# Gate and up tiles of an FFN: 512- and 256-column matmuls in turn, in place of eight and eight

## The chip, the cores and the metric

The kernel runs on one core of a Trainium2 chip. The metric is the device time of one execution in microseconds, the median of several runs.

## The reference

One hybrid decoder layer on x of 256 tokens by 1024, all in float32:

```
x = x + 0.5 * (silu(rms(x) @ w1) * (rms(x) @ w3)) @ w2      # FFN 0, 1024 -> 2816 -> 1024
h = rms(x);  q, k, v, z, xBC, dt = split(h @ w_in)
x = x + concat(rms(attention(q, k, v)), ssd(z, xBC, dt)) @ w_out
x = x + 0.5 * (silu(rms(x) @ w1') * (rms(x) @ w3')) @ w2'   # FFN 1
out = rms(x)
```

Only the two products with w1 ("gate") and w3 ("up") inside the two FFNs matter here.

## The kernel before

Every engine has its program written out by hand, and semaphores order them. Float32 products are made from parts that TensorE multiplies in one pass: a number is kept as a high part and a low part (`w_hi`, `w_lo`, `hT_hi`, `hT_lo`), and a product is high x high + high x low + low x high. ScalarE makes the high parts of the weights (L724), VectorE the low ones (L1286), from what the DMA queue brought into `raw`. VectorE's instruction raises `half_ready`, so a tile that has waited for `half_ready` has both parts.

An FFN's 2816 hidden columns are 22 blocks of 128, two to a pair, 11 pairs. Pair 0 is done in another layout and pairs 1 and 10 with three 256-column matmuls for each row block (L1946 to L1948). Pairs 2 to 9 are done in a loop over i (`wide_step`), in both FFNs: 16 loop steps. A loop step makes four tiles, gate and up for the even and for the odd block of the pair. Each tile (`wide_gate_or_up`) sums over KD = 8 row blocks k of 128 into one PSUM bank (`GU_BANK`) of 128 x 512:

- The 512-column matmul of row block k (L2093) has the high part of the weights as the stationary operand and streams `hT_both`: 256 columns of the high part of the activations and 256 of the low part. The left half of the bank gets high x high, the right half high x low.
- The 256-column matmul of row block k (L2096) has the low part of the weights as the stationary operand and streams the 256 high columns onto the right half.

Each of these matmuls has a weight load (LDWEIGHTS) of its own ahead of it, since no two in a row share the stationary operand. When the last is done, ScalarE copies the bank to SBUF (`copy_halves`, L909) and raises `halves_copied`, on which the next tile waits, as the bank is the same. VectorE adds the halves (L1536), ScalarE takes the silu (L915), VectorE the product (L1542).

Between the tiles TensorE works at the down product of the pair before, cut up by hand into pieces of 5, 5, 5 and 6 matmuls of 512 columns (`down_piece`, L2119). So its order in a loop step is: tile, piece, tile, piece, tile, piece, tile, piece.

Between the FFNs lies the mixer. There, and in pairs 1 and 10, the three products of one row block come from three lines in turn (L1946, L1947, L1948, in `three`), with 512 or 256 columns each; `dt_product` (L2238, L2240) has 256-column matmuls whose stationary operand is only 48 and 16 columns wide.

Of the kernel before, what the change touches and what calls it, by code (L numbers as in the profile page):

```python
# [18 lines left out]
SEQ, D, F = 256, 1024, 2816  # L19
TT = SEQ // P  # L20
KD = D // P
# [47 lines left out]
GU_BANK = 3  # L69
# [30 lines left out]
def build(nc, x_in, w1s, w3s, w2s, norms, w_in, conv_w, conv_b, dt_bias, A_log, D_skip,  # L100
# [4 lines left out]
    with ExitStack() as ctx:  # L105
        def sb(name, shape, dtype=f32):
            return ctx.enter_context(nc.sbuf_tensor(name, shape, dtype))
# [10 lines left out]
        hT_both = sb("hT_both", [P, 12, 2, SEQ], f32r)  # L118
        hT_hi, hT_lo = (hT_both[:, :, j, :] for j in range(2))
# [74 lines left out]
        bank = ctx.enter_context(nc.psum_tensor("bank", [P, 8, 512], f32))  # L194
# [167 lines left out]
        def ffn_half(n, i, odd, kind):  # L362

            r = raw[:, (FFN_UNIT0[n] + kind) % RAW_SLOTS, :]
            return 4 * i + (FFN_HALF0[n] + 2 * odd + kind), FFN_SLOT[n][first_even(n, i, odd) + kind], cols_half(r, odd)
# [1577 lines left out]
        def _(pe):  # L1943
# [9 lines left out]
            def w_cols(slot, k):  # L1953
                return tuple(w[:, slot, k * P:(k + 1) * P] for w in (w_hi, w_lo))
# [131 lines left out]
            def wide_gate_or_up(n, i, odd, kind):  # L2086

                h, slot, _ = ffn_half(n, i, odd, kind)
                pe.wait_ge(half_ready, h + 1)
                if odd or kind:  # L2090
                    pe.wait_ge(halves_copied, 2 * wide_tile(n, i, odd) + kind)
                for k in range(KD):
                    pe.matmul(bank[:, GU_BANK, :], w_cols(slot, k)[0], hT_both[:, k, :, :].rearrange("p j l -> p (j l)"),  # L2093
                              start=k == 0, stop=k == KD - 1, skip_group_check=True)
                for k in range(KD):
                    last = pe.matmul(bank[:, GU_BANK, SEQ:], w_cols(slot, k)[1], hT_hi[:, k, :], start=False,  # L2096
                                     stop=k == KD - 1, skip_group_check=True)
                last.then_inc(up_done if kind else gate_done, 1)

# [28 lines left out]
            def wide_step(n, i):  # L2128

                first = 0  # L2130
                for (odd, kind), count in zip(((0, 0), (0, 1), (1, 0), (1, 1)), DOWN_PARTS):
                    wide_gate_or_up(n, i, odd, kind)
                    down_piece(n, i - 1, first, count)
                    first += count
                pe.wait_ge(halves_copied, 2 * wide_tile(n, i, 1) + 2)
# [390 lines left out]
def wide_tile(n, i, odd):  # L2526

    return 2 * i + (2 * (LAST_PAIR - WIDE_FROM) * n - 2 * WIDE_FROM + odd)
# [79 lines left out]
```

## Time and profile before

| what | value |
|---|---|
| runs | 534.89, 535.09, 535.3 us; median 535.09 |
| profiled execution, span of its instructions | 533.5 us |
| TensorE matmul busy | 524.2 us, 98% |
| weight loads busy | 456.2 us, 86% |
| VectorE, ScalarE busy | 451.9 us (85%), 375.6 us (70%) |
| DMA | 99.68 MB, mean 187 GB/s |

The span goes from the first to the last instruction of the one execution that was profiled. Of that execution the profile has no time beside the span; the median of the timed runs lies 1.6 us above it, which is what a run has around its instructions. The busy times of the engines overlap. Matmuls are pipelined: one starts while the one ahead still drains, so the durations of the records overlap too, and a busy TensorE isn't one at its peak.

### The profile page before, as it was taken

The page shows a single profiled execution, that of the slowest core. Times are in us where ns is not written, and L with a number is a line of the kernel's source. Part 1 is how long each engine was busy: PE and PEld are TensorE (multiplying, and loading weights), DVE is VectorE, ACT ScalarE, POOL GpSimd, SP SyncE. Part 2 cuts the span into 40 slices and gives each one's busy share as a digit, 9 for nine tenths or more (in the row PEclk, how much of TensorE's full clock was granted, in tenths as well). Part 3 has the DMA queues.
Part 4 walks back from the last instruction along what each step waited for, and adds up shares of the span by engine and source line. Part 5 has one row for each costly group of instructions (what it writes and reads, how often), then busy time and mean ns, then how long its engine had stood idle before and what let it go on. Part 6 is the DMA issues. An engine that isn't in the chain of part 4 may idle for free.

```text
span 533.5 us, 8948 instructions
## 1 busy us (share of the span) xinstructions
PE 524.2 (98%) x3085; PEld 456.2 (86%) x3085; DVE 451.9 (85%) x717; ACT 375.6 (70%) x639; POOL 60.6 (11%) x102
## 2 busy tenths in 40 slices
PE   8999999999999999999999999999999999999995
PEld 6998888888889879998888788899888888888894
DVE  6898999999999884877788756779899999999975
ACT  6866677667677574767997864676577776776754
POOL 1002000000000300442532102000000000000015
PEclk9999999999999999999999999999999999999999
DMA  9877656587565546567635254427655676555602
GB/s 266 313 237 246 181 177 213 177 255 236 177 215 179 178 115 208 161 214 250 238 118 199 79 165 152 158 80 238 215 186 169 218 236 218 173 167 168 219 2 79
DMA packets 69965, 99.68 MB, mean 187 GB/s; under 512 B 1941, under 2 KB 55393, under 8 KB 69938
## 3 DMA queue, kind: packets, MB, share of 16 engines
q1 hardware_dynamic: 68336, 94.48, 54.7%
q0 software_dynamic: 1456, 4.59, 2.6%
q8 instruction: 15, 0.25, 0.2%
q10 hardware_dynamic: 146, 0.27, 0.1%
q14 instruction: 12, 0.10, 0.1%
HBM read 98.27 MB, written 1.06 MB: 186 GB/s over the span
## 4 chain that ended last, share of the span: by engine, by line
PE 87%; ACT 5%; DMA 3%; DVE 2%; issue 1%; SPq 1%; POOL 0%; POOLq 0%; ACTq 0%; DVEq 0%
PE bank L2093 22%; PE bank L2119 15%; PE bank L1946 12%; PE bank L2096 11%; PE bank L1948 11%; PE bank L1947 11%; DMA raw<-in_w_in 2%; ACT decay L1110 1%; ACT w_hi L724 1%; PE bank L2199 1%; DMA x<-in_x 1%; SPq L448 1%; ACT xbc L1128 1%; PE bank L2388 1%; DVE w_lo L1286 0%
## 5 line engine op out<-in xcount | busy, mean ns | idle before, releaser
L1286 DVE TENSOR_TENSOR w_lo<-raw,w_hi 128x1024 fp32r<-128x1024 f32 x126 | 153.8, 1224 | 30.6 <-ACT w_hi L724 30.2
L724 ACT ACTIVATE w_hi<-raw 128x1024 fp32r<-128x1024 f32 x126 | 130.5, 1052 | 14.3 <-PE bank L1948 10.2
L2093 PE MATMUL bank<-hT_both,w_hi 128*128 128x512 f32 x512 | 127.7, 391 | 0.1
L2093 PEld LDWEIGHTS bank<-hT_both,w_hi 128*128 128x128 f32 x512 | 93.8, 188 | 22.5 <-issue 3.1
L2096 PEld LDWEIGHTS bank<-hT_both,w_lo 128*128 128x128 f32 x512 | 69.8, 190 | 5.1
L2096 PE MATMUL bank<-hT_both,w_lo 128*128 128x256 f32 x512 | 71.4, 282 | 0.0
L909 ACT ACTIVATE conv_acc<-bank 128x512 f32<-128x512 f32 x64 | 38.4, 599 | 42.4 <-PE bank L2096 42.4
L1946 PE MATMUL bank<-w_hi,hT_both 128*128 128x512 f32 (+1 forms) x176 | 66.0, 375 | 1.3 <-DVE hT_both L1381 0.9
L1946 PE MATMUL bank<-hT_both,w_hi 128*128 128x256 f32 x224 | 63.8, 285 | 0.0
L1948 PE MATMUL bank<-w_hi,hT_both 128*128 128x512 f32 (+1 forms) x176 | 63.6, 361 | 0.0
L1947 PE MATMUL bank<-w_lo,hT_both 128*128 128x512 f32 (+1 forms) x176 | 63.5, 361 | 0.0
L1948 PE MATMUL bank<-hT_both,w_lo 128*128 128x256 f32 x224 | 63.4, 283 | 0.0
L1947 PE MATMUL bank<-hT_both,w_hi 128*128 128x256 f32 x224 | 63.4, 283 | 0.0
L1946 PEld LDWEIGHTS bank<-hT_both,w_hi 128*128 128x128 f32 x224 | 42.9, 192 | 0.5 <-issue 0.2
L1947 PEld LDWEIGHTS bank<-hT_both,w_hi 128*128 128x128 f32 x224 | 43.0, 192 | 0.2
L1948 PEld LDWEIGHTS bank<-hT_both,w_lo 128*128 128x128 f32 x224 | 43.0, 192 | 0.0
L1459 DVE TENSOR_TENSOR sums_lo<-x_tok,sums_hi 128x1536 fp32r<-128x1536 f32 x20 | 35.1, 1756 | 7.4 <-ACT sums_hi L863 7.4
L1946 PEld LDWEIGHTS bank<-w_hi,hT_both 128*128 128x128 f32 x176 | 33.3, 189 | 7.7 <-issue 1.6
L1948 PEld LDWEIGHTS bank<-w_hi,hT_both 128*128 128x128 f32 x176 | 33.2, 189 | 5.2
L1947 PEld LDWEIGHTS bank<-w_lo,hT_both 128*128 128x128 f32 x176 | 33.3, 189 | 4.6 <-issue 0.2
L915 ACT ACTIVATE conv_acc<-conv_acc 128x256 f32<-128x256 f32 x32 | 13.4, 418 | 30.7 <-DVE conv_acc L1536 30.7
L863 ACT ACTIVATE sums_hi<-x_tok 128x1536 fp32r<-128x1536 f32 x20 | 29.6, 1481 | 0.0
(308 smaller groups left out, 962.1 us busy)
## 6 DMA issues: line engine op xcount, KB each, us to landing
raw<-in_ffn_w SPq DMA_DIRECT2D x54, 1024.0 KB, 5.4
raw<-in_w_in SPq DMA_DIRECT2D x16, 1024.0 KB, 5.6
kv_tok<-in_ffn_w SPq DMA_DIRECT2D x10, 1024.0 KB, 6.0
raw<-in_w_out SPq DMA_DIRECT2D x6, 1024.0 KB, 4.9
x<-in_x SPq DMA_DIRECT2D x4, 256.0 KB, 3.9
kv_tok<-in_ffn_w SPq DMA_DIRECT2D x4, 256.0 KB, 5.0
z_silu<-in_ffn_w SPq DMA_DIRECT2D x4, 256.0 KB, 5.4
norm_w<-cs_heads POOLq DMA_DIRECT2D x2, 512.0 KB, 6.0
```

What stands on the lines that cost most here:

```text
L724: act.activation(by_tile(dst) if columns else dst, src, ACT.Copy).then_inc(hi_ready, 1)
L863: act.activation(sums_hi[:, :, :], w2_sum[:, 0:3, :], ACT.Copy).then_inc(sums_hi_ready, 1)
L909: act.activation(halves[:, kind, :, :].rearrange("p j l -> p (j l)"), bank[:, GU_BANK, :], ACT.Copy).then_inc(halves_copied, 1)
L915: act.activation(silu_g, silu_g, ACT.Silu).then_inc(silu_ready, 1)
L1286: dve.tensor_tensor(lo, src, hi, ALU.subtract).then_inc(half_ready, 1)
L1459: dve.tensor_tensor(sums_lo[:, :, :], w2_sum[:, 0:3, :], sums_hi[:, :, :].bitcast(f32), ALU.subtract).then_inc(sums_ready, 1)
L1946: pe.matmul(dst, lhs[0], rhs[0], start=start, stop=False, skip_group_check=True)
L1947: pe.matmul(dst, lhs[0], rhs[1], start=False, stop=False, skip_group_check=True)
L1948: return pe.matmul(dst, lhs[1], rhs[0], start=False, stop=stop, skip_group_check=True)
L2093: pe.matmul(bank[:, GU_BANK, :], w_cols(slot, k)[0], hT_both[:, k, :, :].rearrange("p j l -> p (j l)"), start=k == 0, stop=k == KD - 1, sk ...
L2096: last = pe.matmul(bank[:, GU_BANK, SEQ:], w_cols(slot, k)[1], hT_hi[:, k, :], start=False, stop=k == KD - 1, skip_group_check=True)
L2119: last = pe.matmul(bank[:, P_BANK[j], :], lhs[k // 2], rhs[k % 2], start=start and k == 0, stop=stop and k == 2 and j in (1, 5, 6, 7), ski ...
```

## The change

In `wide_gate_or_up` the two loops over the row blocks are made one. The 256-column matmul of row block k follows the 512-column one of the same row block. All operands, the flags and the semaphore raised by the last matmul are as they were; the sums into the right half of the bank are made in another order.

```diff
@@ wide_gate_or_up(n, i, odd, kind)
                 for k in range(KD):
-                    pe.matmul(bank[:, GU_BANK, :], w_cols(slot, k)[0], hT_both[:, k, :, :].rearrange("p j l -> p (j l)"),
+                    hi, lo = w_cols(slot, k)
+                    pe.matmul(bank[:, GU_BANK, :], hi, hT_both[:, k, :, :].rearrange("p j l -> p (j l)"),
                               start=k == 0, stop=k == KD - 1, skip_group_check=True)
-                for k in range(KD):
-                    last = pe.matmul(bank[:, GU_BANK, SEQ:], w_cols(slot, k)[1], hT_hi[:, k, :], start=False,
+                    last = pe.matmul(bank[:, GU_BANK, SEQ:], lo, hT_hi[:, k, :], start=False,
                                      stop=k == KD - 1, skip_group_check=True)
                 last.then_inc(up_done if kind else gate_done, 1)
```

## Rows read from the trace of the kernel before

**Rows 1.** The page: busy us by engine, and TensorE's granted clock in 40 slices.

```profile
PE 524.2 (98%) x3085; PEld 456.2 (86%) x3085; DVE 451.9 (85%) x717; ACT 375.6 (70%) x639; POOL 60.6 (11%) x102
...
PEclk9999999999999999999999999999999999999999
```

**Rows 2.** Groups by line: count, busy us, mean ns of one, idle before.

```profile
L2093 PE MATMUL bank<-hT_both,w_hi 128*128 128x512 f32 x512 | 127.7, 391 | 0.1
...
L2096 PE MATMUL bank<-hT_both,w_lo 128*128 128x256 f32 x512 | 71.4, 282 | 0.0
...
L909 ACT ACTIVATE conv_acc<-bank 128x512 f32<-128x512 f32 x64 | 38.4, 599 | 42.4 <-PE bank L2096 42.4
```

**Rows 3.** Two stretches inside the loops: busy us by engine, clock, DMA.

```profile
36.00:168.00 132.00, 132.00 (x704) 112.35 (x703) 123.08 (x180) 94.24 (x138) 5.58 (x9) 1.00 0.65 208
374.00:506.00 132.00, 131.93 (x701) 111.97 (x700) 121.61 (x178) 93.66 (x138) 0.00 (x0) 1.00 0.60 197
```

**Rows 4.** The chain of waits from 90 us: start us, us, what.

```profile
100.10 1.81 PE bank L2093 x8
101.91 0.95 PE bank L2096 x8
...
107.06 1.16 PE bank L2119 x5
```

**Rows 5.** Timeline: TensorE from 512 columns to 256, with weight loads (PEld).

```profile
176.52 0.39 PE L1948 MATMUL bank<-sums_hi,asum_lo 128*128 128x512 f32 x1
...
176.75 0.28 PE L1946 MATMUL bank<-hT_both,w_hi 128*128 128x256 f32 x1
176.75 0.19 PEld L1947 LDWEIGHTS bank<-hT_both,w_hi 128*128 128x128 f32 x1
176.86 0.28 PE L1947 MATMUL bank<-hT_both,w_hi 128*128 128x256 f32 x1
...
176.98 0.28 PE L1948 MATMUL bank<-hT_both,w_lo 128*128 128x256 f32 x1
...
177.10 0.28 PE L1946 MATMUL bank<-hT_both,w_hi 128*128 128x256 f32 x1
```

**Rows 6.** Timeline: TensorE from 256 columns to 512, matmuls alone.

```profile
182.38 0.28 PE L1948 MATMUL bank<-hT_both,w_lo 128*128 128x256 f32 x1
182.50 0.40 PE L1946 MATMUL bank<-w_hi,gu_hi 128*128 128x512 f32 x1
182.73 0.40 PE L1947 MATMUL bank<-w_lo,gu_hi 128*128 128x512 f32 x1
182.97 0.39 PE L1948 MATMUL bank<-w_hi,gu_lo 128*128 128x512 f32 x1
183.20 0.40 PE L1946 MATMUL bank<-w_hi,gu_hi 128*128 128x512 f32 x1
183.43 0.39 PE L1947 MATMUL bank<-w_lo,gu_hi 128*128 128x512 f32 x1
183.66 0.39 PE L1948 MATMUL bank<-w_hi,gu_lo 128*128 128x512 f32 x1
```

**Rows 7.** Timeline: first of the 16 narrow-weight matmuls, and the matmul after them.

```profile
203.77 0.28 PE L2238 MATMUL bank<-hT_both,wdt_parts 128*48 128x256 f32 x1
...
205.65 0.28 PE L1946 MATMUL bank<-hT_both,w_hi 128*128 128x256 f32 x1
```

**Rows 8.** Timeline: the copy of the bank after a tile.

```profile
102.90 0.60 ACT L909 ACTIVATE conv_acc<-bank 128x512 f32<-128x512 f32 x1 [0.29 <-PE bank L2096]
```

**Rows 9.** Line L2093: idle time of its engine ahead of it, us and times.

```profile
  issue: 3.1, 15
```

## The prediction

> **What bounds the kernel now.** First the page's busy shares and the clock line [rows 1]: TensorE is busy for 524.2 of 533.5 us, and the granted clock stands at 9 tenths or more in all 40 slices, so all is at the upper of its two levels (2.4 GHz) and no edit here can gain from the clock. Then the groups by line [rows 2]: the 512-column matmuls of L2093 and the 256-column ones of L2096, 512 of each, are the two that change sides. Their mean durations (391 and 282 ns) are no costs: a matmul is pipelined, and what it costs is the distance from its start to the next start. Then the two stretches of loop steps [rows 3]: VectorE works 123.08 of 132 us and ScalarE 94.24, while PE has no idle time, so inside the loops the end is set by TensorE alone, and whatever a tile costs more or less is passed on. The chain of waits says the same and gives the distances [rows 4]: eight matmuls of L2093 in 1.81 us, eight of L2096 in 0.95 us, then a down piece. One 512 and one 256 together cost (1.81 + 0.95) / 8 = 345 ns.
>
> **What the change removes and adds.** No instruction is added or removed: 64 tiles (2 FFNs, 8 pairs, 4 tiles), in each the same 8 + 8 matmuls and 16 weight loads. Only the neighbours change. In a tile of before there are 7 steps 512 to 512, one 512 to 256, 7 steps 256 to 256, and one from 256 to the piece. After, there are 8 steps 512 to 256 and 8 from 256 to 512 (7 in the tile, one to the piece). So I need the step of a matmul by what stands ahead of it.
>
> Where each matmul has a line of its own the timeline shows single starts. After a long run of 512s [rows 5]: 512 to 256 is 176.75 - 176.52 = 0.23 us; the first 256 lasts 0.11 us (176.75 to 176.86), the next 0.12, 0.12. A run of 256s stays at 0.12. The chain's 0.95 for eight [rows 4] less 7 x 0.120 leaves 0.11 for the first; I write 113 ns, which with the seven makes 953. After a long run of 256s [rows 6]: five 512s last 0.23, 0.24, 0.23, 0.23, 0.23 us, together 183.66 - 182.50 = 1.16 us, or 232 ns each; only then come steps as in L2093 (1.81 / 8 = 226 to 227 ns). So there are two conditions of the stream: a quick one (227 and 113 ns) and a slow one (232 and 120 ns). One or two 256s end the quick one, and five 512s bring it back. Before, each tile comes to L2093 just behind the five or six 512s of a piece, hence in the quick condition, and all eight 512s profit; the slow one is paid by the 256s and the five matmuls of the piece.
>
> Why a 256 leaves it is seen in part: a weight load starts only when the matmul ahead of it has started (load at 176.75 beside the matmul at 176.75, [rows 5]), and the matmul that needs it follows 0.11 to 0.12 us later, no more than the 256 columns last. But it isn't the load's length alone: the 16 matmuls of 256 columns whose weights are 48 and 16 columns wide take 205.65 - 203.77 = 1.88 us, 117.5 ns each [rows 7]. A short matmul by itself leaves the stream slow.
>
> The Trainium skill ("TensorE: Matmul & The Clock Gate", Back-to-back issue gap) has the isolated step as N / 2.4 + 2.5 ns, an estimate of 215.7 + 109.2 = 324.9 ns a pair in any order, so by that rule the sum would be 0. The rows are 20 ns a pair above it, and show that a step hangs on its neighbours; I go by the rows.
>
> **The sum.** With 512 and 256 in turn there are never five 512s in a row inside a tile. I take it that the stream stays slow: 232 + 120 = 352 ns a pair. The first pair still comes from a piece, in the quick condition: 227 + 113, 12 ns less. A tile: 8 x 352 - 12 = 2,804 ns. Before, by the same rows: 8 x 227 + 953 = 2,769. That is +35 ns a tile, and 64 x 35 = +2.2 us. The down pieces begin in the slow condition as now: 0.
>
> Bounds of the unknown step, by the nearest rows. Above: every 512 at 235 (the slowest two of [rows 6], 182.97 - 182.50 = 0.47) and every 256 at 120: 8 x 355 - 2,769 = +71 ns, +4.5 us. Below: every 512 at 227 and every 256 at 113: 8 x 340 - 2,769 = -49 ns, -3.1 us, and the piece behind it is at once quick (1.16 us becomes 5 x 227 = 1.135): -25 ns, -1.6 us more; together -4.7 us. I take the upper half, since the slow steps are what the rows show for a 512 that comes after 256s and not after four other 512s.
>
> What costs nothing: the wait for the weights of a tile (half_ready) is counted after the low half is written, so w_lo is there at the tile's start, though it is now wanted 0.2 us in and not 1.8 us. The tile still ends with its 256 of k = 7, whose semaphore lets ScalarE copy the bank (0.29 us of idle ahead of the copy at 102.90, [rows 8]); the copy takes 599 ns [rows 2] beneath a piece of 1.16 us, and the next tile waits for nothing. If that cover went, 64 x some 0.6 us would show; but nothing in it is moved. VectorE and ScalarE, 9 and 38 us below the stretch [rows 3], stay under TensorE even if that gets 3% quicker. The accumulation into one bank is no new distance: a 256 rewrites columns written 256 columns earlier, as in the run of L2096 at 120 ns. The idle time ahead of the first matmul of a tile, 3.1 us in 15 places [rows 9], belongs to the step of the loop and stays.
>
> The profiled span is 533.5 us, the median of the runs 535.09: 1.6 us lie around the span. I add the difference to the median: 535.09 + 2.2 = 537.3.
>
> **The rivals.** (A) Faster. What the run of 256s lacks is a little lead, and each 512 gives it back: a 512 has over 100 ns of slack for the next load, and the first 256 behind one costs 113 [rows 5]. If one 512 is enough, every pair is 227 + 113 = 340: -3.1 us, and 0 to -1.6 us in the pieces; I put it at -4.0, 531.1 us. It decides if the 512 behind a 256 takes under about 231 ns while the 256 stays at 113. The Trainium skill (same page, "What happens when you issue a matmul", step 1) tells of weight loads pulled ahead of running matmuls, and by it long and short steps would even out as in this rival. Against it: loads here start with the matmul ahead and no sooner, and five 512s are needed for recovery, though each has the same slack [rows 6].
> (B) No change. Only the direct neighbour counts: 113 for each 256 (it has a 512 ahead), 233 for each 512 (it has a 256 ahead): 8 x 346 - 2,769 = -1 ns a tile, -0.1 us, 535.0. The loss on one side pays the gain on the other.
> (C) My forecast, slow throughout: 537.3.
> (D) The order does nothing, as the engine evens it out to 345 a pair: same number as B, and counted with it. Something outside the pair (a wait on w_lo or on the copy) is worth little chance.
>
> **How the numbers follow.** C 0.45, A 0.31, B and D 0.20, others 0.04. A change of 0.2% (1.07 us, or 2.1 ns a pair) is about what a measurement of this kernel can tell from none. C lies above it except in its lowest part, A below, B within. A's own spread is 530.4 to 533.5, C's 536.2 to 539.6. With both signs open the range takes most of both: 531.0 to 538.7 leaves out a quarter or so of A and the top of C and the others. C's own range is 536.2 to 538.7.
>
> **What the profile would show.** If C is right: starts of L2093 and L2096 in turn, about 232 ns from a 512 to its 256 and 120 ns back; a tile of gate or up 2.80 us long in the chain where it is now 2.76; the pieces 1.16 us as before; PE busy without idle; VectorE's busy time unchanged. If A is right: 227 and 113, 2.72 us, and the first matmuls of a piece at 227. If B: 233 and 113. The forecast is wrong if the five-matmul recovery is something of long 256 runs only (whatever builds up over eight or more of them), and a single 256 leaves the stream quick; all of the trace's 512s behind 256s come behind at least eight of them, so it can't tell.

## The result and the profile after

| | before | changed |
|---|---|---|
| median of 9 runs | 535.37 us (534.89 to 535.66) | 536.91 us (536.37 to 537.68) |
| span of the profiled execution | 533.5 us | 535.5 us |

The ratio is 1.0029, with a 95% interval of 1.0021 to 1.0038: the changed kernel is slower by 1.5 us, and the span of the profiled execution is 2.0 us longer. The forecast was +2.2.

First the busy times and the clock, on the page of the changed kernel, against [rows 1]:

```profile
PE 526.9 (98%) x3085; PEld 457.1 (85%) x3085; DVE 451.3 (84%) x717; ACT 375.2 (70%) x639; POOL 60.8 (11%) x102
...
PEclk9999999999999999999999999999999999999999
```

TensorE has the same 3085 matmuls and 2.7 us more of busy time; the row of the clock is as it was, at the upper of its two levels. Then its groups by line, against [rows 2] (the 512-column line is now L2094):

```profile
L2094 PE MATMUL bank<-hT_both,w_hi 128*128 128x512 f32 x512 | 182.9, 397 | 0.2 <-DVE q_tok L1531 0.2
...
L2096 PE MATMUL bank<-hT_both,w_lo 128*128 128x256 f32 x512 | 143.5, 280 | 0.0
...
L909 ACT ACTIVATE conv_acc<-bank 128x512 f32<-128x512 f32 x64 | 38.4, 599 | 44.4 <-PE bank L2096 44.4
```

The busy times of 182.9 and 143.5 can't be set against the 127.7 and 71.4 of before: records of the two lines now overlap each other. What can be read is that a 512 lasts 397 ns in place of 391, that there is still no idle time worth the name, and that the copy of L909 is the same 599 ns. TensorE has one new wait in the loops, of 0.2 us (L2094 in the page above). But for that the loss isn't a wait. It is in the steps from start to start. The timeline of the changed kernel, TensorE's matmuls alone, a tile of the odd block's up product (fourth in its loop step):

```profile
100.42 0.40 PE L2094 MATMUL bank<-hT_both,w_hi 128*128 128x512 f32 x1
100.65 0.28 PE L2096 MATMUL bank<-hT_both,w_lo 128*128 128x256 f32 x1
100.77 0.39 PE L2094 MATMUL bank<-hT_both,w_hi 128*128 128x512 f32 x1
...
101.46 0.40 PE L2094 MATMUL bank<-hT_both,w_hi 128*128 128x512 f32 x1
101.70 0.28 PE L2096 MATMUL bank<-hT_both,w_lo 128*128 128x256 f32 x1
101.82 0.40 PE L2094 MATMUL bank<-hT_both,w_hi 128*128 128x512 f32 x1
102.06 0.28 PE L2096 MATMUL bank<-hT_both,w_lo 128*128 128x256 f32 x1
102.17 0.40 PE L2094 MATMUL bank<-hT_both,w_hi 128*128 128x512 f32 x1
...
103.23 0.40 PE L2119 MATMUL bank<-sums_hi,asum_hi 128*128 128x512 f32 x1
```

The tile takes 103.23 - 100.42 = 2.81 us, 351 ns a pair, and its 512s step at 0.23 to 0.24 us. It isn't so in each tile. A third one of a loop step:

```profile
112.61 0.40 PE L2094 MATMUL bank<-hT_both,w_hi 128*128 128x512 f32 x1
112.84 0.28 PE L2096 MATMUL bank<-hT_both,w_lo 128*128 128x256 f32 x1
112.96 0.39 PE L2094 MATMUL bank<-hT_both,w_hi 128*128 128x512 f32 x1
...
115.38 0.39 PE L2119 MATMUL bank<-sums_lo,asum_hi 128*128 128x512 f32 x1
```

Here it is 2.77 us, 347 a pair. Taken from the starts of all 64 tiles, mean ns by place in the loop step, and what the steps settle to:

| tile of the step | before | changed | difference | steps of the changed tile (512, 256, ...), ns |
|---|---|---|---|---|
| first | 2819 | 2839 | +20 | 235 114 232 118 241 120, repeated |
| second | 2768 | 2813 | +45 | the same |
| third | 2789 | 2783 | -6 | 230 117, repeated |
| fourth | 2766 | 2813 | +47 | the same six as the first |

The last column has what most tiles of a place do. By the single tile, 46 of the 64 settle to 353 ns a pair and 18 to 347: of the first tiles 14 and 2, of the second 15 and 1, of the third 1 and 15, of the fourth 16 and none.

The mean is 2786 before and 2812 after: +26 ns, times 64 = +1.7 us. The pieces of five take 1162 in place of 1167 ns, those of six 1391 in place of 1387: 48 x -5 + 16 x 4 = -0.2 us. That makes +1.5 us, as much as the medians differ. It is read from one profiled execution of each kernel, and these two are 2.0 us apart in span; the other 0.5 us lies ahead of the first loop and between the loops, where the program wasn't changed.

### The profile page after: what moved, and what is told of

Same layout as the page of the kernel before. It is cut to its first block, busy times and chain, and to the rows that moved or that the text cites. A ratio compares the mean times of both kernels' runs of the same rounds, so it can differ in the third digit from the quotient of the medians.

```text
span 535.5 us, 8948 instructions
## 1 busy us (share of the span) xinstructions
PE 526.9 (98%) x3085; PEld 457.1 (85%) x3085; DVE 451.3 (84%) x717; ACT 375.2 (70%) x639; POOL 60.8 (11%) x102
## 4 chain that ended last, share of the span: by engine, by line
PE 87%; ACT 5%; DMA 3%; DVE 2%; issue 1%; POOL 1%; POOLq 0%; DVEq 0%; ACTq 0%
PE bank L2094 22%; PE bank L2119 15%; PE bank L2096 11%; PE bank L1946 11%; PE bank L1948 11%; PE bank L1947 11%; DMA z_silu<-cs_heads 2%; PE bank L2199 1%; ACT decay L1110 1%; ACT w_hi L724 1%; DMA cs_heads<-csT 1%; PE bank L2223 1%; ACT xbc L1128 1%; PE bank L2388 1%; ACT w_hi L733 0%
## 5 line engine op out<-in xcount | busy, mean ns | idle before, releaser
L2094 PE MATMUL bank<-hT_both,w_hi 128*128 128x512 f32 x512 | 182.9, 397 | 0.2 <-DVE q_tok L1531 0.2
L2096 PE MATMUL bank<-hT_both,w_lo 128*128 128x256 f32 x512 | 143.5, 280 | 0.0
L2094 PEld LDWEIGHTS bank<-hT_both,w_hi 128*128 128x128 f32 x512 | 96.1, 188 | 25.5 <-issue 3.1
L2096 PEld LDWEIGHTS bank<-hT_both,w_lo 128*128 128x128 f32 x512 | 96.7, 189 | 1.4
L909 ACT ACTIVATE conv_acc<-bank 128x512 f32<-128x512 f32 x64 | 38.4, 599 | 44.4 <-PE bank L2096 44.4
L1948 PE MATMUL bank<-hT_both,w_lo 128*128 128x256 f32 x224 | 63.4, 283 | 0.0
L1946 PEld LDWEIGHTS bank<-hT_both,w_hi 128*128 128x128 f32 x224 | 42.9, 192 | 0.5 <-issue 0.2
L1947 PEld LDWEIGHTS bank<-hT_both,w_hi 128*128 128x128 f32 x224 | 43.0, 192 | 0.2
L1948 PEld LDWEIGHTS bank<-hT_both,w_lo 128*128 128x128 f32 x224 | 42.9, 192 | 0.0
```

The source lines that it names most:

```text
L909: act.activation(halves[:, kind, :, :].rearrange("p j l -> p (j l)"), bank[:, GU_BANK, :], ACT.Copy).then_inc(halves_copied, 1)
L1946: pe.matmul(dst, lhs[0], rhs[0], start=start, stop=False, skip_group_check=True)
L1947: pe.matmul(dst, lhs[0], rhs[1], start=False, stop=False, skip_group_check=True)
L1948: return pe.matmul(dst, lhs[1], rhs[0], start=False, stop=stop, skip_group_check=True)
L2094: pe.matmul(bank[:, GU_BANK, :], hi, hT_both[:, k, :, :].rearrange("p j l -> p (j l)"), start=k == 0, stop=k == KD - 1, skip_group_check=True)
L2096: last = pe.matmul(bank[:, GU_BANK, SEQ:], lo, hT_hi[:, k, :], start=False, stop=k == KD - 1, skip_group_check=True)
```

## The experiments

In the edits below `...` stands for arguments that are as they were.

**Does a single 256 spoil the stream?** The trace of before had 512s only behind long runs of 256s. So one 256 is put between two groups of four 512s, and two kernels have groups of two and of four; a fourth has the changed order with the 256s added to the other half of the bank.

```diff
 # one_apart (the order of the tile's matmuls; low = the 256-column one)
+for k, low in [(k, 0) for k in range(4)] + [(0, 1)] + [(k, 0) for k in range(4, KD)] + [(k, 1) for k in range(1, KD)]:
 # twos and fours, with g = 2 and g = 4
+for k, low in [(s + j, low) for s in range(0, KD, g) for low in (0, 1) for j in range(g)]:
 # left_half, on the changed kernel
-pe.matmul(bank[:, GU_BANK, SEQ:], lo, hT_hi[:, k, :], ...)
+pe.matmul(bank[:, GU_BANK, 0:SEQ], lo, hT_hi[:, k, :], ...)
```

Expected of one apart:

> One 256-column matmul is put behind the fourth 512, the other seven stay behind the eighth. Slow-stream theory: the single 256 steps at 113 ns, and the four 512s behind it at 233, 236, 228, 233: +20 ns a tile, +1.0 to 1.3 us. Neighbour theory: 234, 227, 227, 227 behind it and the 256 itself at 113: 0 to +0.3 us. If a single 256 leaves the stream quick: 227 four times, 0 or slightly faster than before.

The timeline of that kernel, a fourth tile of a loop step (L2098 is the 512, L2095 the 256; the view puts neighbours of one line into one row):

```profile
99.73 1.07 PE L2098 MATMUL bank<-hT_both,w_hi 128*128 128x512 f32 x4
100.64 0.28 PE L2095 MATMUL bank<-hT_both,w_lo 128*128 128x256 f32 x1
100.75 1.09 PE L2098 MATMUL bank<-hT_both,w_hi 128*128 128x512 f32 x4
101.68 0.99 PE L2095 MATMUL bank<-hT_both,w_lo 128*128 128x256 f32 x7
102.51 0.39 PE L2121 MATMUL bank<-sums_hi,asum_hi 128*128 128x512 f32 x1
```

The four 512s ahead take 100.64 - 99.73 = 0.91 us, the four behind the single 256 take 0.93; medians over the 64 tiles are 227 (231 for the first) and 232, 235, 228, 232 ns. The single 256 itself steps at 113. A single 256 does leave the stream slow, and the slowness lasts over the four (the third, at 228, is near the quick step): the neighbour theory (234, then 227) falls, and so does "only long runs do it". The seven 256s that follow cost 117 to 120 and not 120 throughout, which I had not expected and which pays for a part: the tile's mean is 2793 ns, +7. The time was 535.7 against 535.37, ratio 1.0008 (0.9999 to 1.0017): under the +1.0 to 1.3 us that I had put on it.

> The tile goes 512 512 256 256, four times. Slow-stream theory (a single 256-column matmul leaves the stream slow, and five or so 512s in a row are needed to end that): both 512s of a group step at about 233 to 235 ns, the 256s at 117 to 120, tile 2.81 to 2.82 us as in the changed kernel, time +1.5 us against the kernel before. Neighbour theory (only the matmul directly ahead counts): the first 512 of a group 234, the second 227, the 256s 117 and 120, tile 2.79 us, time about +0.5 us or less.

In groups of two the 512s step at 233 to 235 (the second one of the first group at 229, of the third at 231), as the slow-stream theory has it, and in no group is the second at 227. But the 256s step at 113 to 119, the tile takes 2796 ns and not 2.81 to 2.82 us, and the piece of six, behind the fourth tile, is quick (1370 against 1387). Time 535.65, ratio 1.0005 (0.9996 to 1.0014): the 512s stepped as the slow-stream theory expected, but the time, +0.3 us, is where the neighbour theory had put it.

> The tile goes four 512s, four 256s, four 512s, four 256s. Slow-stream theory: first four 512s 227 ns (they come from a down piece), the second four 233, 236, 228, 233, tile about 2.79 us against 2.77 in the middle of the tiles of before: +20 ns a tile, +1.0 to 1.3 us. Neighbour theory: second four 234, 227, 227, 227, tile 2.77 us, +0.1 us.

Medians: the second four 512s 233, 236, 228, 233 as written down, but the first four 236, 229, 231, 227 and not 227 throughout; 256s 114 to 120; tile 2800. Time 536.04, ratio 1.0010 (1.0001 to 1.0019), +0.5 us, half of what was expected. So the order of the times isn't the order of the group sizes (eight 0, four +0.5, two +0.3 with intervals that overlap, one +1.5): the number of turns alone doesn't give the price.

> As the changed kernel, but each 256-column matmul adds to the left half of the bank, which the 512 ahead wrote first and not last (the halves are added later, so the result is the same sum). Slow-stream and neighbour theory: steps as in the changed kernel, 234 and 117 ns, +1.5 us against before. If it is the closeness of the second write to the same columns of the bank that slows the stream: steps go back to 227 and 113, tile 2.72 us, 3 us faster than before.

Mean steps 234.7 and 116.5 ns, tile 2810, 536.8 us, ratio 1.0023 (1.0014 to 1.0032): as the changed kernel. Which half of the bank the 256 adds to has no part in it.

**What makes it slow: a matmul that is short for the load beneath it, the turning of operands, or the mixing of widths?** Four kernels, all with the changed order, each timed and profiled once. The edits:

```diff
 # all_512: the low weights stream all of hT_both
-pe.matmul(bank[:, GU_BANK, SEQ:], lo, hT_hi[:, k, :], ...)
+pe.matmul(bank[:, GU_BANK, :], lo, hT_both[:, k, :, :].rearrange("p j l -> p (j l)"), ...)
 # w384: the same, cut to 384 columns
+pe.matmul(bank[:, GU_BANK, 0:384], lo, hT_both[:, k, :, :].rearrange("p j l -> p (j l)")[:, 0:384], ...)
 # hi_narrow
-pe.matmul(bank[:, GU_BANK, :], hi, ...)
+pe.matmul(bank[0:64, GU_BANK, :], hi[:, 0:64], ...)
 # lo_narrow
-pe.matmul(bank[:, GU_BANK, SEQ:], lo, ...)
+pe.matmul(bank[0:64, GU_BANK, SEQ:], lo[:, 0:64], ...)
```

> As the changed kernel, but the matmul of the low weights streams all 512 columns of hT_both too, so low x low is added to the result. The order alternates as before, only no matmul is short. Load-cover theory (what makes the stream slow is a matmul that is shorter than the weight load beneath it): 226 to 227 ns for every matmul of a tile, tile 3.63 us, and every down piece at 227 a matmul (5 in 1.13 us). Rival, the turning from w_hi to w_lo or the adding to the same bank makes it slow: 232 to 235 ns for each.

Its timeline, the end of a third tile and the start of the piece behind it:

```profile
111.30 0.39 PE L2094 MATMUL bank<-hT_both,w_hi 128*128 128x512 f32 x1
111.52 0.39 PE L2096 MATMUL bank<-hT_both,w_lo 128*128 128x512 f32 x1
111.75 0.39 PE L2094 MATMUL bank<-hT_both,w_hi 128*128 128x512 f32 x1
111.98 0.39 PE L2096 MATMUL bank<-hT_both,w_lo 128*128 128x512 f32 x1
112.20 0.39 PE L2119 MATMUL bank<-sums_lo,asum_hi 128*128 128x512 f32 x1
...
112.88 0.39 PE L2119 MATMUL bank<-sums_lo,asum_hi 128*128 128x512 f32 x1
```

From 111.30 to 112.88 seven steps of 226 ns, in the tile and in the piece, with the high and the low weights in turn: 227 by the median at all 16 places (589.64 us, as there are more columns). Turning from one operand to the other costs nothing. Before, a piece of five took 1167 ns; here it takes 1135. But dear steps don't need a change of width. A first tile of this kernel, in a window with the loads, whose first load comes late:

```profile
98.88 0.19 PEld L2094 LDWEIGHTS bank<-hT_both,w_hi 128*128 128x128 f32 x1 [0.20 <-issue]
98.94 0.44 PE L2094 MATMUL bank<-hT_both,w_hi 128*128 128x512 f32 x1
...
99.22 0.40 PE L2096 MATMUL bank<-hT_both,w_lo 128*128 128x512 f32 x1
...
99.45 0.39 PE L2094 MATMUL bank<-hT_both,w_hi 128*128 128x512 f32 x1
...
99.68 0.39 PE L2096 MATMUL bank<-hT_both,w_lo 128*128 128x512 f32 x1
```

Its steps are 276, 233, 231, 226 ns; the second tile of that loop step, at 103.77, has nine dear ones (237, 234, 236, 224, 231, 235, 229, 232, 231) before it comes to 227, with nothing but 512s around.

> As the changed kernel, but the matmul of the low weights streams 384 columns (the 256 high ones and half of the low ones) onto the first 384 of the bank, so half of low x low is added. 384 columns last 160 ns at 2.4 GHz, above the 110 to 118 ns from a weight load to its matmul. Load-cover theory: 512s at 227, the 384s at about 170 ns, tile 3.18 us. Rival, any change of width makes the stream slow: 512s at 234, 384s at 173 or more, tile 3.25 us.

The timeline of that kernel:

```profile
110.42 0.40 PE L2094 MATMUL bank<-hT_both,w_hi 128*128 128x512 f32 x1
110.65 0.34 PE L2096 MATMUL bank<-hT_both,w_lo 128*128 128x384 f32 x1
110.83 0.40 PE L2094 MATMUL bank<-hT_both,w_hi 128*128 128x512 f32 x1
...
111.66 0.40 PE L2119 MATMUL bank<-sums_hi,asum_hi 128*128 128x512 f32 x1
```

Three pairs in 111.66 - 110.42 = 1.24 us, 413 ns each, 237 and 176; the mean tile is 3299 ns. 384 columns last 160 ns at 2.4 GHz, and beneath a 256 a full-width load has its matmul 110 to 118 ns behind it, so here it has more time than it needs. Yet the pair's excess over its columns is larger than with 256 (413 - 373 = 40 ns against 351.5 - 320 = 31.5). The load-cover theory as written falls; what all_512 and w384 differ in is the mixing of widths.

> As the changed kernel, but the 512-column matmul has only the first 64 columns of the high weights as its stationary operand, so that half of the rows of high x high and high x low are left out. The weight load that runs beneath the 256-column matmul is then half as wide. Load-cover theory: the steps go to 227 and 113, tile 2.72 us. Rival, a 256-column matmul leaves the stream slow whatever is loaded beneath it (the 48- and 16-column weights of before stepped at 117.5): 233 and 117.

The timeline, in the second half of a first tile of a loop step:

```profile
105.38 0.39 PE L2094 MATMUL bank<-hT_both,w_hi 128*64 128x512 f32 x1
105.60 0.28 PE L2096 MATMUL bank<-hT_both,w_lo 128*128 128x256 f32 x1
105.72 0.39 PE L2094 MATMUL bank<-hT_both,w_hi 128*64 128x512 f32 x1
105.94 0.28 PE L2096 MATMUL bank<-hT_both,w_lo 128*128 128x256 f32 x1
106.06 0.39 PE L2094 MATMUL bank<-hT_both,w_hi 128*64 128x512 f32 x1
```

Two pairs in 106.06 - 105.38 = 0.68 us, 340 a pair: 227 and 114. The steps come to that in the second half of a tile and stay there (medians of the first half 236, 116, 224, 115, 230, 116, 232, 117), so a tile takes 2749 ns and not the 2.72 us expected, and the run 533.32 us, 2.1 us less than the kernel before beside it (one run of each; the runs of the kernel before span 0.8 us above). So an order of mixed widths can be quick, and the load does have a part in it.

> As the changed kernel, but the 256-column matmul has only the first 64 columns of the low weights as its stationary operand, so that half of the rows of low x high are left out. The narrow load now runs beneath the 512-column matmul, where there was room anyway. Both theories: no change, 234 and 117 ns, tile 2.81 us. If it is the sum of loads that counts, and not which matmul lies above them: as quick as with the narrow high weights.

Its steps settle at 229 and 117, tile 2786 ns, 535.59 us against 535.38: a middle value, the same time as before the change. Both theories had said 234. It isn't only the load beneath the short matmul that matters.

**Widths and turns.** Three kernels, each run once, test the mixing theory with 384 columns, and a fourth has one more place for the run of 256s.

```diff
 # both_384, on the changed kernel: [:, 0:384] of the bank and of hT_both (here: both) for the high and for the low weights
+pe.matmul(bank[:, GU_BANK, 0:384], hi, both[:, 0:384], ...); pe.matmul(bank[:, GU_BANK, 0:384], lo, both[:, 0:384], ...)
 # w384_blocks: the 512s and 384s of w384, eight and eight
+for k, low in [(k, low) for low in (0, 1) for k in range(KD)]:
 # w384_hi_narrow: w384 with bank[0:64, ...] and hi[:, 0:64]
 # middle
+for k, low in [(k, 0) for k in range(4)] + [(k, 1) for k in range(KD)] + [(k, 0) for k in range(4, KD)]:
```

> Both matmuls of a row block stream 384 columns, in turn (left out: high x high and low x high stay, high x low is made for the first 128 tokens only, and half of low x low is added). Mixing theory (matmuls of one width follow each other at N / 2.4 + 13.3 ns, and it is the turning between widths that costs more): 173 ns each, tile 2.78 us. Width theory (384 columns are slow by themselves): 176 or more each.

Its timeline, the first tile after a piece of six:

```profile
104.29 0.35 PE L2094 MATMUL bank<-hT_both,w_hi 128*128 128x384 f32 x1
104.48 0.33 PE L2096 MATMUL bank<-hT_both,w_lo 128*128 128x384 f32 x1
...
105.01 0.34 PE L2094 MATMUL bank<-hT_both,w_hi 128*128 128x384 f32 x1
105.19 0.34 PE L2096 MATMUL bank<-hT_both,w_lo 128*128 128x384 f32 x1
...
105.89 0.33 PE L2096 MATMUL bank<-hT_both,w_lo 128*128 128x384 f32 x1
...
106.93 0.33 PE L2096 MATMUL bank<-hT_both,w_lo 128*128 128x384 f32 x1
```

The first four steps take 105.01 - 104.29 = 0.72 us, 180 each; from 105.89 on six take 1.04, 173 each. Medians over the tiles: 177, 175, 177, 182, 175, 174, then 173 ten times. 384 columns are not slow by themselves. They are slow for up to six matmuls after 512s. The loads have full width here and their records last 188 ns, longer than the step of 173: nor does a load record longer than the step make the stream slow.

> 512s and 384s as in the run with 384 columns, but eight and eight (half of low x low is added). Mixing theory: 227 for the 512s, 173 for the 384s, with a few slower ones at each turn: tile 3.20 us against 3.30 in turn. Width theory: 384s at 176 as in turn, 512s at 227, tile 3.23 us.

Medians: 512s 236, 228, 232, 231, then 227 four times; 384s 171, 175, 177, 185, 176, 182, then 173 twice. The mean tile of 3254 ns is over both figures written down (3.20 and 3.23), but 45 ns under the 3299 of the same matmuls in turn. At both turns there are dear steps and then the width's own one, but not equally many: six behind the turn to 384, and behind the turn back the five of the piece (229, 233, 236, 224, 232 by the mean) and four more in the tile, nine.

> 512s and 384s in turn, the high weights 64 columns wide (half the rows of high x high and high x low left out, half of low x low added). With 256-column matmuls that narrow load brought the steps to 227 and 114 ns. If the length of the load beneath the short matmul decides: 227 and 173, tile 3.20 us. If with 384 columns, where the full load has room anyway, it plays no part: 237 and 176, tile 3.30 us.

233.1 and 174.3 ns by the mean, tile 3259: between the two expectations, 40 ns under w384. The narrow load helps here too, where there was room for the full one, but doesn't bring the stream to 227.

> The eight 256s are put between the fourth and the fifth 512: one change to 256 columns and one back in a tile, as before the change, but the way back lies in the tile and not in the down piece. Slow-stream theory: tile 908 + 953 + 930 = 2.79 us, then a piece of 231 and four of 227, 1.14 us: the sum is that of before, time within 0.2%. If what counts is where the tile and the piece meet (semaphores, the copy): a difference of more than 0.2%.

The timeline, a fourth tile and the start of the piece behind it (L2121 is the down product):

```profile
100.31 1.07 PE L2098 MATMUL bank<-hT_both,w_hi 128*128 128x512 f32 x4
101.21 1.12 PE L2095 MATMUL bank<-hT_both,w_lo 128*128 128x256 f32 x8
102.17 1.09 PE L2098 MATMUL bank<-hT_both,w_hi 128*128 128x512 f32 x4
103.10 0.39 PE L2121 MATMUL bank<-sums_hi,asum_hi 128*128 128x512 f32 x1
...
104.23 0.39 PE L2121 MATMUL bank<-w_hi,asum_lo 128*128 128x512 f32 x1
```

The second four 512s take 0.93 us, and the five steps of the piece 104.23 - 103.10 = 1.13: the dear steps have moved from the piece (1147 by the mean, 1167 before) into the tile (2814, 2786 before). Time 535.75, ratio 1.0004 (0.9995 to 1.0013), as expected. No order that was tried with the full products beats the one before the change.

## Why the prediction was right, and where its terms were off

The changed kernel is slower, and by slower steps of TensorE, as case C had it. The prediction had given C a chance of 0.45 only, and its range of 531.0 to 538.7 held a gain as well as a loss. Of the size, +2.2 us against +1.5, and of the mechanism not all came out:

- **What bounds the kernel.** Right: in the loops the added time, 1.5 of the 2.0 us between the spans, lies in TensorE's own steps; the new waits in them come to 0.2 us, and the cover of the copy held (it lasts 599 ns as before, and there is no idle time of TensorE behind it).
- **Two conditions of the stream, and a single 256 ends the quick one.** That a single 256 makes the 512s behind it dearer is shown by the run with one 256 apart (232, 235, 228, 232 behind it) and by the groups of two. But the two conditions, 227 and 113 against 232 and 120, are not what the runs show. 120 ns is no sign of a slow stream: it is the settled step of a 256, 13.3 ns above its columns just as 227 is for a 512 and 173 for a 384. What the runs show is a settled step for each width, and some uneven dear ones behind a disturbance. A change of width is one. A late load seems to be another, seen in the traces but tested by no run: behind it the first tile of before steps at 254, 236, 228, 232, 231, as a piece does behind 256s (233, 236, 228, 233, 231).
- **Nothing gives the quick one back within a tile, so C and not A.** Right for this order: no tile of the changed kernel settles to 227 and 113; only first pairs have it. The step of the argument that rival A built on, that one 512 is enough, is refuted for full-width weights; with the high weights half as wide (hi_narrow) the alternation does come to 227 and 114.
- **The price of a slow pair, 232 + 120 = 352.** The sum was right, its parts were not: 234.8 and 116.7 ns by the mean, 351.5. That the two misses make up for each other is luck, as nothing in the prediction tied one to the other. A 256 behind a slow 512 is cheaper than one in a run, a 512 behind a single 256 dearer than one of the five.
- **The first pair in the quick condition, -12 ns.** Missed in three of four tiles: by the median the first two steps are 227 and 114 in the second tile of a loop step, but 254 and 118, 235 and 117, 236 and 116 in the others. Five matmuls of a piece don't always bring the stream home.
- **All tiles alike.** Missed. The third tile of a loop step settles to 230 and 117, 347 ns a pair. That is rival B's price but not B's mechanism, which had 233 and 113. Most of the others went to the row of six steps with 353 a pair.
- **The tile of before, 2,769 ns.** This is the term that was mis-sized. It is right for the second and the fourth tile (2768, 2766), but the first had 2819 and the third 2789. The chain that [rows 4] is taken from shows it, a few rows on (a first tile at 104.25, a second at 108.22, a third at 112.17):

```profile
104.25 1.86 PE bank L2093 x8
...
108.22 1.81 PE bank L2093 x8
...
110.99 1.18 PE bank L2119 x5
112.17 1.84 PE bank L2093 x8
```

  The prediction took the one row of 1.81 us for all 64 tiles. At these two places a load comes late (0.18 us of issue ahead of it) and stretches a step, to 254 ns in the first tile and to 250 in the piece ahead of the third, and 512s behind it are dear: 258, 234, 230, 232, 231 ns by the mean of the first tiles. Where the tile was dear before, the change added less, +20 and -6 ns against +45 and +47; for the third it also counts that it settles to 347. Without their first steps the tiles take 2549 ns by the mean of all 64, where I had 2542; after the change 2574, where I had 2577. So +25 ns a tile in place of +35, +1.6 us, against +2.2.
- **The Trainium skill's isolated step** ("TensorE: Matmul & The Clock Gate", Back-to-back issue gap) gives an estimate of 512 / 2.4 + 256 / 2.4 + 5 = 325.0 ns a pair in any order (the prediction has 324.9, from a 215.7 that is 215.8). The measured pair is 348 ns before and 351.5 after, by the mean of all tiles, so it hangs on the order; the measurement decides.

What stays open is the mechanism beneath. The loads have a part in it (half-width loads beneath the 256 or 384 take the pair from 351.5 to 344 and from 412 to 407 by the mean; half-width loads beneath the 512 from 351.5 to 348), and it isn't their length against the matmul's alone, since 384 columns are worse than 256. Why a tile goes to 347 or to 353, with the same instructions, was not found either; the only difference seen is what they start from. So the experiments show that mixing 512 with a shorter width makes the steps dear, and that neither 512 nor 384 alone, nor the turning of the operands, does; why it does stays open.

## What to carry to other kernels

In a stream that TensorE alone bounds, a turn between matmuls of different column counts costs something, though no wait shows it: the 512s or 384s behind it step dearly, some five or more of them if there are that many, here 20 to 25 ns in sum for a turn to 256 columns and back (the five 512s of a piece 1167 ns and not 1135, less 7 ns that the first 256 saves). The price doesn't add up by the turn: to the tile of 2786 ns one more 256 apart or one more group (the fours) added 7 and 14 ns, three more groups (the twos) 10, the full alternation, seven more, 26. Eight and eight had the lowest median of the full orders that were tried, though three of them (one apart, twos, middle) can't be told from it, with intervals between 0.9995 and 1.0017. Price a reordering by starts, not by durations, and for each place of the loop, not by the best tile; a gain or loss of 1 to 2% of such a stretch (347 or 353 ns a pair) can hang on how it starts.

## What the runs showed that was not expected

- In a uniform run each width settles to one step: 512 columns 227 ns, 384 columns 173, 256 columns 120. At the granted 2.4 GHz the columns alone are 213.3, 160 and 106.7 ns, so each has 13.3 ns on top. A 512 and a 256 at these steps make 347 ns; the alternation came to 347 in 18 tiles, to 353 in 46, and with half-width high weights to 340.
- Mixed in turn the excess a matmul is 15.8 ns with 256 ((351.5 - 320) / 2) and 19.5 with 384 ((412.4 - 373.3) / 2): the pair closer in width is the dearer one.
- The changed order repeats over three pairs (235 114 232 118 241 120 ns) in the first, second and fourth tile of most loop steps, and in the third over one pair (230 117) or over two (233 117 231 113).
- The same order with a narrower stationary operand for the 512s was 2.1 us quicker than the kernel before (one run beside one), so the width of a load counts in a stream in which the profile shows no wait for one.
